# Hybrid encoder on one core: state-space tables moved between engines, feed-forward unrolled

## The edit

- The tables' loops are unrolled, with static addresses.
- w1: the powers p1 are transposed once during the input projection, stored to DRAM (q_d), and loaded again by GpSimd's queue, broadcast over the 16 channels, beside a B that the host has transposed and repeated. GpSimd makes each table in six operations in the final layout and stores it itself. Tables 0 and 1 (EARLY = 2) are made before ScalarE copies the transposed probabilities; the rest follow after attention's products. TensorE's transposes of w1t and ScalarE's copies of them go.
- w2: the factor coef goes into p2 once, and no longer into C. C is loaded per table, two ahead, and copied to PSUM by ScalarE; VectorE's six operations stand between the splits. w2 has two buffers.
- Bz comes padded from the host, in two buffers. Most of kext is copied by ScalarE.
- ScalarE's and VectorE's split of the down weights moves behind the split of h. The kernels' matmuls stand between the two halves of gate and up.

```diff
+            for k in range(KT):
+                early = k < EARLY
+                if k == EARLY:
+                    pool.wait_ge(s["w1_out"], 16 * EARLY)
+                    pool.wait_ge(s["pv_ps"], 1)
+                    pool.wait_ge(s["bT_ps"], 1)
+                    load_q(k, w1q[k % 2])
+                    load_bt(k, Bt)
+                if not early and k + 1 < KT:
+                    if k > EARLY:
+                        pool.wait_ge(s["w1_out"], 16 * k)
+                    load_q(k + 1, w1q[(k + 1) % 2])
...
+                pstep(pool.tensor_tensor(t0, q_im, b_im, ALU.mult))
+                pstep(pool.tensor_tensor(t1, q_im, b_re, ALU.mult))
+                pstep(pool.tensor_tensor(q_im, q_re, b_im, ALU.mult))
+                pstep(pool.tensor_tensor(q_re, q_re, b_re, ALU.mult))
+                if k + 1 < KT and k + 1 != EARLY:
+                    load_bt(k + 1, bt)
+                pstep(pool.tensor_tensor(q_re, q_re, t0, ALU.subtract))
+                pstep(pool.tensor_tensor(q_im, q_im, t1, ALU.add))
+                pool.dma_start(w1_d[k], q.rearrange("z a b c -> z (a b c)")).then_inc(s["w1_out"], 16)
+                if k + 1 < EARLY:
+                    pool.wait_ge(s["w1_out"], 16 * (k + 1))
+                    load_q(k + 1, w1q[0])
...
             for n in range(4):
+                if n == 2:
+                    pe.wait_ge(s["p1_ok"], 1)
+                    for x in range(2):
+                        for k2 in range(KT // 2):
+                            mm = pe.transpose(ps[:, 3 + 4 * x, k2 * P:(k2 + 1) * P],
+                                              p1[:, x, 2 * k2:2 * k2 + 2].rearrange("z k l d p -> z (k l d p)"),
+                                              ident[:])
+                        mm.then_inc(s["p1t_ps"], 1)
+                if n == 3:
+                    pe.wait_ge(s["p1t_sb"], 2)
...
+            for c in range(NCH):
+                ffn_gate_up(c, 0)
+                if 1 <= c <= KT:
+                    s5_kernels_pe(c - 1)
+                ffn_gate_up(c, 1)
+                if c:
+                    ffn_down(c - 1, c == 1, False)
+                if 1 <= c <= KT:
+                    pe.wait_ge(s["kext_sb"], 2 * c)
                 ffn_turn_h(c)
...
             act.activation(gst[:, 2, :], gst[:, 2, :], ACT.Sqrt).then_inc(s["ln_std"], 1)
+            act.wait_ge(s["w1_out"], 16 * EARLY)
             for hd in range(HQ):
...
+            for c in range(NCH):
+                if c < NCH - 1:
                     ffn_hi(c + 1, 0)
                 act.wait_ge(s["ffn_used"], 2 * c + 2)
-                if not first:
+                if c:
                     act.wait_ge(s["ffn_h"], c)
                 act.activation(sg[:], ps[:, 4:4 + MT, 0:FC], ACT.Silu).then_inc(s["ffn_silu"], 1)
-                if not last:
+                if c < NCH - 1:
                     ffn_hi(c + 1, 1)
-                ffn_hi(c, 2, first)
+                if c + 1 < KT:
+                    c_to_psum(c + 1)
+                if 1 <= c <= KT:
+                    kext_out(c - 1)
                 act.wait_ge(s["ffn_tr"], c + 1)
                 act.copy(ffn_hTh[:].rearrange("z m t n -> z (m t n)"), ps[:, 6, 0:MT * FC]).then_inc(s["ffn_hT_hi"], 1)
...
+                ffn_hi(c, 2, c == 0)
...
+            def w2_first(k):
+
+                w, C_ = w2[k % 2], [Cps[:, x].unsqueeze(2).to_broadcast([P, 2 * PR, L + 1, CG]) for x in range(2)]
+                P_ = [p2[:, x, k].rearrange("z d p l -> z (d p) l").unsqueeze(3).to_broadcast([P, 2 * PR, L + 1, CG])
+                      for x in range(2)]
+                dve.wait_ge(s["c_ps"], k + 1)
+                if k >= 2:
+                    dve.wait_ge(s["w2_out"], 16 * (k - 1))
+                    dve.wait_ge(s["kgen_ps"], k - 1)
+                tt(w[:, 0], C_[0], P_[0], MUL)
+                tt(ta, C_[1], P_[1], MUL)
+                tt(w[:, 0], w[:, 0], ta, SUB_)
+                tt(w[:, 1], C_[0], P_[1], MUL)
...
+            for c in range(NCH):
+                if c < KT:
+                    w2_first(c)
+                if c < NCH - 1:
                     ffn_lo(c + 1, 0)
+                if c < KT:
+                    w2_second(c)
                 dve.wait_ge(s["ffn_silu"], c + 1)
-                if not first:
+                if c:
                     dve.wait_ge(s["ffn_tr"], c)
                 dve.tensor_tensor(h[:], sg[:], ps[:, 4:4 + MT, FC:2 * FC], MUL).then_inc(s["ffn_h"], 1)
-                if not last:
+                if c < KT:
+                    w2_third(c)
+                if c < NCH - 1:
                     ffn_lo(c + 1, 1)
-                ffn_lo(c, 2)
+                if 1 <= c <= KT:
+                    kext_centre(c - 1)
                 dve.wait_ge(s["ffn_hT_hi"], c + 1)
                 low_of(ffn_hTl[:].rearrange("z m t n -> z (m t n)"), ps[:, 6, 0:MT * FC],
                        ffn_hTh[:].rearrange("z m t n -> z (m t n)")).then_inc(s["ffn_hT_lo"], 1)
...
+                ffn_lo(c, 2)
             norm(1, rest_of("ffn_tile"))
```

More of the change, by code:

```diff
@@ L46 @@
 NEG = -1e30
+EARLY = 2
 L, NC, CG, PS = 8, 32, 16, 64
@@ L175, in build @@
         r = Region(PER * ITEM, KT * IN_W)
-        ta, tb = r(2 * PR, L + 1, CG), r(2 * PR, L + 1, CG)
-        w1 = r(16, P)
+        ta = r(2 * PR, L + 1, CG)
+        w2 = [r(2, 2 * PR, L + 1, CG) for _ in range(2)]
         ffn_hTh = over_mem("ffn_hTh", r.at, [MT, SUB, P])
         ffn_hTl = over_mem("ffn_hTl", r.at + MT * FC, [MT, SUB, P])
-        ffn_xl = over_mem("ffn_xl", r.at + 2 * MT * FC, [MT, KT, P])
-        assert r.at + 2 * MT * FC + MT * D <= r.end
+        r(2 * MT * FC)
+        Ck, Bz = [r(2, 2 * PR, CG)], [r(2, 2 * PR, 2, CG)]
+        kext = r(2 * L - 1, CG)
+        Dd, Dp, eye16 = r(KT, CG), r(KT), r(CG)
         ffn_xh = nc.alloc_sbuf_tensor_at("ffn_xh", [P, MT, KT, P], F32R, offset=xT_base)
@@ L185, in build @@
         p2, coef = r(2, KT, 2, PR, L + 1), r(2, NT)
+        Ck.append(r(2, 2 * PR, CG))
+        Bz.append(r(2, 2 * PR, 2, CG))
         P1_AT = MEM - 2 * NT * L
-        p1 = Region(P1_AT)(2, KT, 2, PR, L)
+        p1 = Region(P1_AT)(2, KT, L, 2, PR)
         ffn_wh = over_mem("ffn_wh", S5_SLOT * ITEM, [PER, ITEM])
         ffn_wl = over_mem("ffn_wl", (S5_SLOT + PER) * ITEM, [PER, ITEM])
[L191 to L201, removed]
+        r = Region((S5_SLOT + 2 * PER) * ITEM)
+        ffn_xl = over_mem("ffn_xl", r.at, [MT, KT, P])
+        r(MT * D)
+        w1q_at = r.at
+        w1q = [r(2 * PR, 2, P) for _ in range(2)]
+        Bt = r(2 * PR, 2, P)
+        w1_t = r(2, 2 * PR, P)
+        early_t = mem[:, w1q_at - 2 * D:w1q_at].rearrange("z (a b c) -> z a b c", a=2, b=2 * PR)
+        Cps = ps[:, 7, 0:2 * 2 * PR * CG].rearrange("z (x a c) -> z x a c", x=2, c=CG)
         r = Region(end=P1_AT)
@@ L208, in build @@
         pr_ = r(HQ, MT, SEQ)
+        bout = r(MT, 512)
+        cs = r(MT, 2, HD // 2)
+        den = r(4, HQ * MT)
+        gst = r(4, MT * G)
+        mixT = r(KT, SEQ)
+        assert r.at == w1q_at
         pT = r(HQ, 2, SEQ)
-        mixT = r(KT, SEQ)
         sguT, sgub = r(G, P), r(G)
         sgln = r(2, 512)
-        bout = r(MT, 512)
         mask = r(MT, SEQ)
-        cs = r(MT, 2, HD // 2)
         sink = r(HQ)
-        mxs, den = r(HQ, MT), r(4, HQ * MT)
+        mxs = r(HQ, MT)
         rtmp = r(2, HQ + HKV, HD // 2)
-        gst = r(4, MT * G)
         start = [pT.rearrange("z a b c -> z (a b c)"), res[:].rearrange("z a b -> z (a b)")]
@@ L224, in build @@
         sm = start[1][:, 0:24 * NT].rearrange("z (a b) -> z a b", a=24)
+        pc_a, pc_b = (start[0][:, at:at + NT * (L + 1)].rearrange("z (t l) -> z t l", l=L + 1)
+                      for at in (2048, 3072))
         pow_a, pow_b = start[1][:, 24 * NT:28 * NT], start[1][:, 28 * NT:32 * NT]
@@ L243, in dram @@
             return nc.dram_tensor(name, shape, F32, kind="Internal").ap()
+        q_d = dram("q_d", (KT, L * 2 * PR, 2, P))
         w1_d = dram("w1_d", (KT, P, 16 * P))
@@ L309, in _ @@
                 sp.dma_start(dst, src).then_inc(s["const_in"], 16)
+            for x, src in enumerate((sg, h)):
+                sp.wait_ge(s["p1t_sb"], x + 1)
+                qv = q_d[:, :, x].rearrange("(a b) l n -> b l a n", b=2)
+                for b in range(2):
+                    sp.dma_start(qv[b], src[64 * b:64 * b + 64].rearrange("z m (a n) -> z (m a) n", n=P)
+                                 ).then_inc(s["q_out"], 16)
             sp.wait_ge(s["proj_ps"], 8)
@@ L333, in _, with load_bz @@
+            def load_bz(k):
+                if k >= 2:
+                    sp.wait_ge(s["kgen_ps"], k - 1)
+                sp.dma_start(Bz[k % 2].rearrange("z a b c d -> z (a b c d)"), a["s5_bz"][k]).then_inc(s[f"bz_in{k % 2}"], 16)
             sp.wait_ge(s["op_ps"], 2)
-            for dst, n in ((Bp, "s5_b"), (Cp, "s5_c")):
-                sp.dma_start(dst.rearrange("z a b c d e -> z (a b c d e)"), a[n]).then_inc(s["s5_in"], 16)
+            load_c(0)
```

(232 more changed lines are left out.)

79 lines of the change are left out of this document (16 added, 63 removed).

## The program it belongs to

```python
def swiglu(x, w_gate, w_up, w_down):                 # layer 0, D_FF = 2816
    return (jax.nn.silu(x @ w_gate) * (x @ w_up)) @ w_down

def mixer_c(x, lam_re, lam_im, log_dt, b_re, b_im, c_re, c_im, d_skip, w_val, w_gate):
    ...                                              # per direction:
        lam_bar = jnp.exp(lam * dt)
        b_bar = ((lam_bar - 1.0) / lam)[..., None] * bmat
        bu = jnp.einsum('gpc,bsgc->bsgp', b_bar, uc)
        a = jnp.broadcast_to(lam_bar, (1, S, S5_GROUPS, S5_STATE))
        _, states = lax.associative_scan(_ssm_combine, (a, bu), reverse=reverse, axis=1)
        y = y + jnp.einsum('gcp,bsgp->bsgc', cmat, states).real
    y = jax.nn.gelu(y.reshape(Bsz, S, D_MODEL)).astype(x.dtype)
    return (y @ w_val) * jax.nn.sigmoid(y @ w_gate)

for layer in range(2):
    if layer == 0:
        x = layer_norm(ALPHA * x + mixer_ab(x, ...), ...)   # attention and spatial gating
        x = layer_norm(ALPHA * x + swiglu(x, ...), ...)
    else:
        x = layer_norm(ALPHA * x + mixer_c(x, ...), ...)
        x = layer_norm(ALPHA * x + moe_swiglu(x, ...), ...)  # top 2 of 8 experts
```

## Baseline

| what | value |
|---|---|
| time, median of 3 | 1482.34 us |
| the profiled execution's own time | 1482.95 us |
| its span | 1481.1 us |
| TensorE busy | 1278.4 us (86%) |
| VectorE busy | 1172.4 us (79%) |
| ScalarE busy | 763.9 us (52%) |
| GpSimd busy | 209.9 us (14%) |
| feed-forward of layer 0 | 155.1 to 443.3 us of the span |
| experts of layer 1 | from about 574 us to the end |

### Its profile

The page is one execution under the profiler, slowest core; times in us unless marked ns, Lnnn a source line. Parts: engine busy times, 40 slices in busy tenths (PEclk is TensorE's granted clock), DMA queues, the critical chain, the costliest instruction groups (busy, mean ns, idle before and its releaser), DMA issues.

```text
span 1481.1 us, 19267 instructions
## 1 busy us (share of the span) xinstructions
PE 1278.4 (86%) x6682; PEld 1028.0 (69%) x6682; DVE 1172.4 (79%) x1347; ACT 763.9 (52%) x743; POOL 209.9 (14%) x164
## 2 busy tenths in 40 slices
PE   6938897688785568879999999999999999999994
PEld 3523675566664456668888888888888888888883
DVE  8574599889833773649979989799799898897996
ACT  1231332232321124337767767677677676776772
POOL 0000057567740000055000000000000000000000
PEclk9979898889985568969999999999999999999998
DMA  8220454566535845428979979979799799797960
GB/s 303 86 114 36 192 208 172 188 231 215 191 118 231 327 185 235 170 86 337 359 308 367 373 300 376 373 299 373 294 380 367 307 373 364 311 365 318 355 268 29
DMA packets 67175, 388.19 MB, mean 262 GB/s; under 512 B 7360, under 2 KB 20416, under 8 KB 23360
## 3 DMA queue, kind: packets, MB, share of 16 engines
q1 hardware_dynamic: 65984, 383.50, 66.4%
q0 software_dynamic: 1152, 4.19, 0.8%
HBM read 364.60 MB, written 23.07 MB: 262 GB/s over the span
## 4 chain that ended last, share of the span: by engine, by line
PE 67%; DVE 21%; issue 6%; ACT 4%; DMA 1%; DVEq 0%; SPq 0%; ACTq 0%
PE ps L524 18%; PE ps L526 18%; PE ps L525 17%; DVE mem L1178 9%; PE ps L654 3%; ACT wh L575 2%; PE ps L716 2%; DVE mem L1467 2%; PE ps L782 2%; PE ps L543 1%; DVE ffn_wl L1401 1%; DVE sg L1178 1%; PE ps L835 1%; DVE mem L1185 1%; DVE res L1185 1%
## 5 line engine op out<-in xcount | busy, mean ns | idle before, releaser
L597 DVE TENSOR_TENSOR wl<-mem,wh 128x2048 fp32r<-128x2048 f32 x266 | 609.2, 2293 | 74.0 <-ACT wh L575 72.6
L575 ACT CAST wh<-mem 128x2048 fp32r<-128x2048 f32 x266 | 507.6, 1912 | 128.0 <-PE ps L526 127.8
L524 PE MATMUL ps<-wh,xl 128*128 128x512 f32 x704 | 281.4, 400 | 3.0 <-DVE xl L1408 1.6
L526 PE MATMUL ps<-wh,xh 128*128 128x512 f32 x704 | 274.9, 391 | 0.0
L525 PE MATMUL ps<-wl,xh 128*128 128x512 f32 x704 | 274.3, 390 | 0.0
L524 PEld LDWEIGHTS ps<-wh,xl 128*128 128x128 f32 x704 | 132.1, 188 | 30.1 <-issue 4.9
L526 PEld LDWEIGHTS ps<-wh,xh 128*128 128x128 f32 x704 | 132.1, 188 | 28.6
L525 PEld LDWEIGHTS ps<-wl,xh 128*128 128x128 f32 x704 | 132.4, 188 | 25.4
L524 PE MATMUL ps<-wh,hTl 128*128 128x512 f32 x352 | 137.8, 392 | 2.0 <-DVE hTl L612 2.0
L526 PE MATMUL ps<-wh,hTh 128*128 128x512 f32 x352 | 137.2, 390 | 0.0
L525 PE MATMUL ps<-wl,hTh 128*128 128x512 f32 x352 | 137.0, 389 | 0.0
(11 more groups left out here) (241 smaller groups left out, 1765.6 us busy)
## 6 DMA issues: line engine op xcount, KB each, us to landing
mem<-in_moe_w SPq DMA_DIRECT2D x266, 1024.0 KB, 6.7
mem<-in_ffn_w SPq DMA_DIRECT2D x33, 1024.0 KB, 4.9
w_d<-mem SPq DMA_DIRECT2D x8, 1152.0 KB, 4.2
mem<-w_d SPq DMA_DIRECT2D x8, 1152.0 KB, 7.3
w_d<-mem SPq DMA_DIRECT2D x8, 1024.0 KB, 9.3
mem<-in_glu_w SPq DMA_DIRECT2D x8, 1024.0 KB, 9.2
mem<-w_d SPq DMA_DIRECT2D x8, 1024.0 KB, 7.1
mem<-in_w_in SPq DMA_DIRECT2D x4, 1792.0 KB, 17.9
```

What stands on the lines that cost most here:

```text
L524: pe.matmul(o, ll, rh, start=start, stop=False)
L526: return pe.matmul(o, lh, rh, start=False, stop=stop)
L575: act.copy(wh[:, j, :], ring[:, slot, :]).then_inc(s["gu_hi" if j < 2 else "dn_hi"], 1)
L597: dve.tensor_tensor(wl[:, j, :], ring[:, slot, :], wh[:, j, :].bitcast(F32), ALU.subtract).then_inc(s["gu_lo" if j < 2 else "dn_lo"], 1)
```

## A guess before measuring

The prediction took VectorE to bound the feed-forward's loop. It had 53 us gained there and 10 us lost in all ahead of it, so 43 us gained: 1438 us, between 1410 and 1463.

## Timing with the edit

The kernel now needs 1.4% less time.

The kernel with the change takes 1461.95 us (median of 4 runs, 1460.98 to 1463.03), against 1482.72 us (4 runs) of the kernel before beside it. The ratio is 0.9864, with a 95% interval of 0.9847 to 0.9881. The forecast was 1438 us, between 1410 and 1463. The gain of 1.4% is clear of the noise, but it is under 2%, so it counts as the "same" to which the forecast gave 0.02.

A forecast was written before the change was run, and what follows sets the result against it.

The forecast's parts named there:

- softmax's wait for GpSimd's two early tables: Ahead of the feed-forward: probability copies wait until GpSimd has stored two tables, at 107 us; about 8 us lost.
- Loads and stores: GpSimd's two early tables, ahead of softmax: two loads and two stores of 5 to 8 us each, from 48 us on.
- The price of GpSimd inside the feed-forward: Feed-forward loop: GpSimd's six large operations per table still slow VectorE's splits; 4 us more for the first five chunks.
- the hand-overs between engines: Feed-forward chunk without GpSimd: TensorE needs about 19 us; in-order hand-overs should make the period about 20.5.
- The stage's total: Feed-forward: eight table chunks and three light ones, about 235 us, replace 288 us; 53 us gained.
- The strongest way to a slower kernel: GpSimd's tables and DMA delay softmax by 30 us, chunks stay near 28 us: about 1,500 us; slower 0.05.

## Review

### Why the prediction was wrong in size and right in direction

The kernel got faster, as forecast, but by 20.8 us where about 44 were forecast (1438 us; it takes 1461.95, at the very edge of the range of 1410 to 1463). The gain and the loss against it were both named; one term was far too small.

- **Main cause of the outcome.** The feed-forward of layer 0 got 45.8 us shorter (288.2 to 242.4), and 28.6 us were lost ahead of it. The stage got shorter because VectorE, which had set its pace, is busy there for 57.6 us less (233.1 to 175.4). For the copies into a padded B this is shown: with four copies per table of their size put back, the feed-forward took 260.2 us, 17.8 longer. With the spreading of the table operations undone it took 4.6 longer, so the order did little. Moving two of the eight tables out of the stage counts too: with one of them moved back in, the stage took 6.8 us longer. These parts need not add up. The rest was not tested one by one: C read from PSUM, the smaller kernel copies, C no longer multiplied beforehand, TensorE's transposes gone, the second buffers.
- **The step that failed: softmax's wait for GpSimd's two early tables.** The forecast had both tables stored at 107 us and a loss of 8 us (10 with the transposes). They were stored at 123.5, and the stage ahead lost 28.6. With one early table in place of two the feed-forward began at 157.4 us instead of 183.7, and the kernel took 1444.6 us. The mechanism was foreseen and mis-sized. The start was right (48.3 us, where 48 was forecast), and the arithmetic nearly: 31.6 us in all (64.35 to 79.7, and 102.8 to 119.05), where 30 were forecast. The term that was mis-sized is the loads. Loads and stores had been put at 5 to 8 us each, 29 us for all four. The two stores took 10.6 and 4.2 us, 14.8 together, which is within that. The first pair of loads (1 MB each) took 15.3 us and the second load of powers 11.6, and with their issuing both make 27.7 us, where half of the 29 would be 14.5. That wasn't other traffic: from 48.5 to 64 us the DMA engines moved 2.10 MB, all for these two loads, and from 93 to 103 us the second load of powers and 0.01 MB else. Why a load of 1 MB on GpSimd's queue takes that long by itself, no run shows. Only the first store met a crowd, behind 7 MB of weights that SyncE had asked for from 67.4 us on: it took 10.6 us, and the last store, alone, 4.2. The work behind the wait (copies, attention products) took 8.6 us to spatial gating's first matmul, where 5.4 had been allowed.
- **The price of GpSimd inside the feed-forward** was nearly right: 20.5 us a chunk without it and 24.5 beside it were forecast, 19.7 and 23.9 came. Without the six late tables the stage took 217.0 us, so they cost 25.4. The forecast named only GpSimd's arithmetic for this. It does stretch VectorE's splits, from 2.29 us to 2.75 on average. But with the arithmetic left out and the transfers kept the stage still took 244.5 us, and with the transfers left out and the arithmetic kept 236.2: a second cause of like size, full DMA, lay behind the first. So it was in part luck that the size came out. In a chunk without GpSimd TensorE is busy for 19.2 of the 19.7 us, so the hand-overs between engines add 0.5 us, where the forecast allowed 1.5 on top of TensorE's 19.
- **The stage's total** was put at 235 us and came to 242.4. The forecast counts eleven chunks. The ten steps from the first h (the product of gate and up) to the last took 211.9 us, but the first came 14.9 us after the start, and the end 15.6 after the last. These two make 30.5 us, for which a sum of eleven chunks leaves one.
- **The strongest way to a slower kernel**, softmax 30 us late and a chunk near 28 us, was half true: spatial gating, behind softmax, began 27.7 us late (132.1 against 104.4), but the chunks kept their gain.

What GpSimd slows on VectorE and what it doesn't is plain in the rows: four of the six table operations read C from PSUM and took 1.35 us each beside GpSimd, while the subtraction, which reads SBUF twice, took 2.33 on average with the late tables in the stage and 1.36 without them. The Trainium skill, page "SBUF — State Buffer", section "Who interferes with whom", states that a VectorE instruction with at most one SBUF input, outside the 2-port modes, does not contend with GpSimd, and that one with two SBUF inputs contends with a GpSimd instruction that reads SBUF, as these do. The traces agree, with the times above.

### What to carry to other kernels

Where work is moved to an engine with time to spare, ask first who waits for its result: table 1, made by an idle engine, held up softmax for 26 us while the same work in the stage behind it cost 6.8. Price a chain of load, compute and store by the time that such transfers take on the queue that will issue them, before you look for other traffic: here two loads and one more took 27.7 us with the DMA engines nearly to themselves. See also which buffer makes the chain serial: the second table's load waited 10.6 us for the first one's store. And before you take one cause of a slowdown for the whole, leave it out alone: here the second stood ready to take its place.

### What the runs showed of the hardware that was not expected

**Small stores can hold up the queue that issues them.** SyncE issues the eight stores of a kernel table (64 KB each) ahead of the next weights. Its timeline in the changed kernel (start us, us, engine, line, op, names, count):

```profile
249.13 15.55 SPq L373 DMA_DIRECT2D t_d<-mem  x8
264.72 2.34 SPq L341 DMA_DIRECT2D mem<-in_ffn_w  x2
...
272.31 15.60 SPq L373 DMA_DIRECT2D t_d<-mem  x8
287.96 4.17 SPq L341 DMA_DIRECT2D mem<-in_ffn_w  x2
```

and without the late tables:

```profile
256.29 5.42 SPq L373 DMA_DIRECT2D t_d<-mem  x8
261.76 8.10 SPq L341 DMA_DIRECT2D mem<-in_ffn_w  x2
```

Issuing eight stores took 15.6 us for two of the eight tables and 12.4 for a third, all with GpSimd's transfers under way, and 4.9 to 5.8 us for the others; without the late tables none took over 5.4. Not every store was slow: the median was 0.57 us, the longest 6.15. The weights behind them were asked for that much later. The Trainium skill, page "DMA: Bandwidth & Descriptors", section "Issuing engines are not separate DMA queues", states that transfers of all issuing engines run on the same 16 DMA engines and interleave; the traces agree, as between 183 and 330 us SyncE's transfers took 59.3% of these engines' time and GpSimd's 32.3%. It also states that the time to initiate a DMA is usually small relative to the DMA itself; how long one of these stores was under way no view here shows, but at 15.6 us for 512 KB the issuing alone was long.

**What GpSimd costs VectorE doesn't shrink with the instruction.** A multiply of one element per partition (128x1) took 2.00 us beside GpSimd where it takes 0.16 else. It stands in the layer norm ahead of the feed-forward in the changed kernel (the chain of waits, then GpSimd's timeline):

```profile
163.29 0.17 DVE ln_s L1377
163.49 2.00 DVE ln_s L1193
165.51 0.17 DVE ln_s L1193
...
162.25 3.21 POOL L490 TENSOR_TENSOR mem<-mem 128x1024 f32<-128x1024 f32 x1
165.53 2.34 POOL L491 TENSOR_TENSOR mem<-mem 128x1024 f32<-128x1024 f32 x1
```

The multiply ended at 165.49 us, and GpSimd's operation beside it at 165.46; the next such multiply, from 165.89 us on, ended at 167.90, and GpSimd's at 167.87. Both times the small multiply took what was left of the large operation.
